# Three conditioning sums later in VectorE's order, in the attention stage of a two-layer decoder

## The edit

VectorE's order takes both remaining low parts directly behind `hc_copied()`, then copies and the first maxima, and puts `ada_mid(1)`, `ada_mid(2)` and `ada_mid(3)` behind them; `scaled(1)`, `maxima(2)` and `cmp_probs(0)` also change places. ScalarE takes the high part of the fourth query piece ahead of the first copy of queries.

```diff
-            weight_high(q0 + 2); inner_tanh_done(); q_half(0); weight_high(q0 + 3); gates_sigmoid(); exps(0)
+            weight_high(q0 + 2); inner_tanh_done(); weight_high(q0 + 3); q_half(0); gates_sigmoid(); exps(0)
             cmp_exps(0); exps(1); q_half(1); copied(0); cmp_turned(0); exps(2); exps(3); copied(1); o_high(0)
...
-            cmp_blocks(); weight_low(q0 + 1); inner_copied(); inner_done(); hc_copied(); ada_mid(1)
-            weight_low(q0 + 2); maxima(0); weight_low(q0 + 3); gates_copied(); k_copied(); scaled(0); ada_mid(2)
-            maxima(1); v_copied(); cmp_shifted(0); maxima(2); cmp_probs(0); scaled(1); ada_mid(3); maxima(3)
+            cmp_blocks(); weight_low(q0 + 1); inner_copied(); inner_done(); hc_copied(); weight_low(q0 + 2)
+            weight_low(q0 + 3); k_copied(); maxima(0); gates_copied(); v_copied(); maxima(1); scaled(0); ada_mid(1)
+            cmp_shifted(0); scaled(1); maxima(2); ada_mid(2); cmp_probs(0); maxima(3); ada_mid(3)
             cmp_shifted(1); scaled(2); scaled(3); o_low(0); maxima(4); maxima(5); piece_low(0); scaled(4); o_low(1)
```

## The program it belongs to

```python
sh1, sc1, gt1, sh2, sc2, gt2 = split(silu(c) @ ada_w[layer] + ada_b[layer], 6)
h = modulate(rms_norm(x, norm_g[layer, 0]), sh1, sc1)
qg = h @ w_qg                                   # queries and gate logits
k_cmp = gelu(flat_k @ k_w1) @ k_w2              # compressed keys; v_cmp likewise
p_c = masked_softmax(q @ k_cmp); o_c = p_c @ v_cmp
p_s = softmax(q @ k_slc); o_s = p_s @ v_slc     # selected blocks
p_w = softmax(q @ k_win); o_w = p_w @ v_win     # window
y = (g0 * o_c + g1 * o_s + g2 * o_w) @ w_o
x = x + gt1 * rms_norm(y, norm_g[layer, 1])
h = modulate(rms_norm(x, norm_g[layer, 2]), sh2, sc2)
```

## Where the time went without the edit

| what | value |
|---|---|
| time, median of 3 (lowest to highest) | 862.16 us (858.97 to 863.49) |
| profiled execution: span | 858.7 us |
| busy: TensorE, VectorE, ScalarE | 795.5, 661.9, 426.5 us |
| chain that ended last: TensorE, VectorE | 55%, 36% |
| low parts, L1128: mean of one | 2206 ns |
| attention, 575 to 600 us: busy TensorE, VectorE, ScalarE | 20.77, 23.32, 19.64 of 25 us |
| VectorE: compressed scores shifted (first half, L1658 to L1661) | 574.63 to 575.92 us |
| TensorE: compressed probabilities turned and unit 3 scored (L2431 to L2393) | 578.89 to 580.71 us |

### One profiled run, no edit

The page is one execution under the profiler, slowest core; times in us unless marked ns, Lnnn a source line. Parts: engine busy times, 40 slices in busy tenths (PEclk is TensorE's granted clock), DMA queues, the critical chain, the costliest instruction groups (busy, mean ns, idle before and its releaser), DMA issues.

```text
span 858.7 us, 18084 instructions
## 1 busy us (share of the span) xinstructions
PE 795.5 (93%) x7660; PEld 693.7 (81%) x7660; DVE 661.9 (77%) x703; ACT 426.5 (50%) x626; POOL 128.5 (15%) x201
## 2 busy tenths in 40 slices
PE   2899999899989998999998989998989999999997
PEld 2699798788867797999997879975667999999975
DVE  5788988999878689999999475499864897555552
ACT  3376823555544644344444554348846544444431
POOL 8710003644621300000000032300000000000000
PEclk9999999999999999999999999999999999999999
DMA  9934244424260869999995467835005387555541
GB/s 350 339 116 152 93 152 152 140 102 128 77 221 3 300 240 364 345 379 375 375 377 211 152 200 218 250 102 196 2 1 184 130 324 243 180 179 184 196 147 50
DMA packets 71839, 170.20 MB, mean 198 GB/s; under 512 B 5432, under 2 KB 6736, under 8 KB 71760
## 3 DMA queue, kind: packets, MB, share of 16 engines
q1 hardware_dynamic: 68784, 160.75, 53.9%
q0 software_dynamic: 2416, 7.15, 3.0%
q10 hardware_dynamic: 560, 1.14, 0.4%
HBM read 166.42 MB, written 1.05 MB: 195 GB/s over the span
## 4 chain that ended last, share of the span: by engine, by line
PE 55%; DVE 36%; ACT 3%; DMA 2%; issue 2%; SPq 0%; DVEq 0%; ACTq 0%
DVE wlo L1128 10%; DVE acc L1519 8%; PE ps L1909 5%; PE ps L1911 5%; PE ps L1913 5%; PE ps L1898 4%; PE ps L1900 4%; PE ps L1901 4%; PE ps L1804 3%; PE ps L1806 2%; PE ps L1807 2%; DVE gt L1097 2%; DMA raw<-in_ada_w_dram 2%; PE ps L1780 2%; PE ps L2016 2%
## 5 line engine op out<-in xcount | busy, mean ns | idle before, releaser
L1128 DVE TENSOR_TENSOR wlo<-raw,whi 128x2048 fp32r<-128x2048 f32 (+1 forms) x98 | 216.1, 2206 | 52.2 <-ACT whi L657 49.9
L657 ACT ACTIVATE whi<-raw 128x2048 fp32r<-128x2048 f32 (+1 forms) x98 | 179.3, 1841 | 150.0 <-DMA raw<-in_mlp_down_dram 86.6
L1898 PE MATMUL ps<-gboth,whi 128*128 128x256 f32 x512 | 145.7, 285 | 4.4 <-ACT gboth L933 2.4
L1900 PE MATMUL ps<-gboth,whi 128*128 128x256 f32 x512 | 145.6, 284 | 0.0
L1901 PE MATMUL ps<-gboth,wlo 128*128 128x256 f32 x512 | 145.6, 284 | 0.0
L1909 PE MATMUL ps<-whi,hidhi 128*128 128x512 f32 x256 | 100.9, 394 | 6.9 <-DVE wlo L1128 6.9
L1898 PEld LDWEIGHTS ps<-gboth,whi 128*128 128x128 f32 x512 | 99.0, 193 | 6.3 <-ACT gboth L933 3.2
L1911 PE MATMUL ps<-whi,hidlo 128*128 128x512 f32 x256 | 99.8, 390 | 0.0
L1913 PE MATMUL ps<-wlo,hidhi 128*128 128x512 f32 x256 | 99.6, 389 | 0.0
L1900 PEld LDWEIGHTS ps<-gboth,whi 128*128 128x128 f32 x512 | 98.9, 193 | 0.3
L1901 PEld LDWEIGHTS ps<-gboth,wlo 128*128 128x128 f32 x512 | 99.0, 193 | 0.0
(11 more groups left out here) (385 smaller groups left out, 1614.3 us busy)
## 6 DMA issues: line engine op xcount, KB each, us to landing
raw<-in_mlp_up_dram SPq DMA_DIRECT2D x32, 1024.0 KB, 6.4
raw<-in_mlp_down_dram SPq DMA_DIRECT2D x32, 1024.0 KB, 5.5
raw<-in_ada_w_dram SPq DMA_DIRECT2D x24, 1024.0 KB, 6.8
late<-in_ada_w_dram SPq DMA_DIRECT2D x24, 1024.0 KB, 9.2
late<-in_kv_ada_w_dram SPq DMA_DIRECT2D x8, 1024.0 KB, 8.1
raw<-in_kv_w_dram SPq DMA_DIRECT2D x6, 1024.0 KB, 6.5
raw<-in_rw_k_dram SPq DMA_DIRECT2D x4, 1024.0 KB, 9.9
raw<-in_rw_r_dram SPq DMA_DIRECT2D x4, 1024.0 KB, 5.0
```

The lines of the kernel that those rows point to most:

```text
L657: ins = sc.activation(whi[i][:, ks, :], raw[i][:, :].rearrange("p (k n) -> p k n", k=4)[:, ks, :], ACT.Copy)
L1128: ins = dv.tensor_tensor(wlo[i][:, ks, :], raw[i][:, :].rearrange("p (k n) -> p k n", k=4)[:, ks, :], whi[i][:, ks, :].bitcast(F32), ALU.s ...
L1898: mm(out_, whi[b][:, k, cols], hi[:, k0 + k, :], start=(first and k == 0 and m % 2 == 0), stop=False, skip_group_check=True)
L1900: mm(out_, whi[b][:, k, cols], lo[:, k0 + k, :], start=False, stop=False, skip_group_check=True)
```

## Forecast, written ahead of the run

VectorE was taken to set the attention stage's end; about 9.5 us of new idle against 6.7 removed puts its later order some 2.5 us back, giving 864.5 us, range 860.8 to 867.0.

## Timing with the edit

Run time stayed within half a per cent, up by 0.38%.

| | time, median (lowest to highest) | profiled execution: span |
|---|---|---|
| before, beside the change | 863.39 us (858.17 to 866.19, 16 runs) | 858.7 us |
| with the change | 865.87 us (863.91 to 870.34, 16 runs) | 863.1 us |

The ratio of after to before is 1.0038, with a 95% interval of 1.0024 to 1.0051. The kernel became slower by about 3.3 us by the ratio (0.0038 of 863.39), or 2.5 us by the medians; both are under 0.5%. A span is not a time: in every run listed with both, the time is 1.7 to 1.8 us above the span.

A forecast was written before the change was run, and what follows sets the result against it.

The forecast's parts named there:

- the early low parts would fill VectorE's wait for the conditioning weights: VectorE, attention stage: two low parts, about 2.2 us each, go into 6.74 us of idle time, on the face winning 4.5 us.
- the third query piece could start only about 1.5 us sooner: TensorE, before 564.22 us: gate products, first scores and turned gates still precede the piece, limiting its gain to about 1.5 us.
- VectorE would wait for the compressed scores: VectorE after sum 1, done by about 568.5 us: waits 2 us for compressed scores ending near 570.4 instead of 571.9.
- the scaling of unit 1 would wait for ScalarE: VectorE behind the shift ending near 571.7 us: waits until 573.9 for ScalarE's compressed and unit 1 exponentials, 2.2 us in all.
- the compressed probabilities would come late: VectorE: scaling 1, maxima 2, compressed probabilities (4.6 us) and sum 2 (2.6) done at 581.1 against 578.84; TensorE idles from 577.
- VectorE would then wait for the scores of unit 3: VectorE before maxima 3: waits while TensorE needs 1.8 us to turn probabilities and score unit 3; maxima 3 end at 584.2.
- the new idle time: VectorE, attention stage: about 9.5 us of new idle exceeds the 6.7 removed, so the order behind runs some 2.5 us later.
- the end of sum 1: VectorE, attention stage: sum 1 done by about 568.5 us, before the wait for the compressed scores.
- the waits for compressed scores and exponentials might shrink to nothing: Strongest way to the other side, VectorE: waits of 2 and 2.2 us vanish as compressed scores come sooner; time about 860.3 us.

## Afterwards

### Why the prediction was right

The main cause: in VectorE's new order the first compressed probabilities (`cmp_probs(0)`) stand behind the scaling of unit 1 (`scaled(1)`) and the second conditioning sum (`ada_mid(2)`), so they reach TensorE 4.3 us after it has finished the fourth query piece. Together with the waits on the way, VectorE idles 10.03 us between the copies of the compressed hidden layer (`hc_copied()`) and the end of the second shift of compressed scores (`cmp_shifted(1)`), where it idled 6.74 us before. With the maxima of unit 2 and the probabilities put ahead of those two again, and all else of the change kept, the kernel took 860.39 us beside 862.39 us before; with the three sums and what stands behind them in their old order, and only the low parts and ScalarE's high part early, it took 859.5 us.

The forecast was 864.5 us, slower by about 2.5 us; the measured median was 865.87 us, against 863.39 us for the kernel before. In the list, "the copy" is the last of `hc_copied()` on VectorE, and the stretch runs from its start to the end of that second shift.

- That the early low parts would fill VectorE's wait for the conditioning weights, and by themselves win about 4.5 us: right. With the old order behind them, and with ScalarE's high part early, they shortened the stretch by 4.0 us and the time by 3.2 us (0.37% of 862.39).
- That the third query piece could start only about 1.5 us sooner, so that VectorE would wait for the compressed scores: right in kind, and a little off in size. Counted from the copy, it started 2.1 us sooner, and the wait was 1.34 us, not 2.
- That the scaling of unit 1 would wait for ScalarE, whose exponentials of that unit stand behind the compressed ones: right, 2.36 us against 2.2. With those two exchanged on ScalarE this wait went. The maxima of unit 1 were done at 564.44 us, yet its exponentials began at 571.20, behind the compressed ones. The Trainium skill (Perfetto Trace Analysis, section Tensor Engine Instruction (MATMUL, LD_WEIGHTS)) says that ScalarE and VectorE take their instructions strictly in order; the trace agrees, with ScalarE idle for 8.10 us ahead of the compressed exponentials, and the others ready for the last 6.45 us of it.
- That the compressed probabilities would come late (forecast 581.1 us, measured 580.4) and leave TensorE idle, and that VectorE would then wait for the scores of unit 3: right, but this wait was mis-sized, 2.91 us against some 1.8. What was left out is TensorE's clock, which fell to half behind the gap of 4.29 us. With the gap filled by products that nothing uses, the clock stayed up and the wait was 1.99 us: the clock's share is about 0.9 us.
- That the new idle time, forecast as 9.5 us against 6.7, would pass to the end: right, in a sum of 10.03 us. Two waits of it, 1.05 us for the compressed keys and 2.37 us for the scores of unit 0, the prediction did not name; they stand only in its instant for the end of sum 1, 568.5 us, which came at 568.22. That the sum fits so well is in part luck: the wait for the compressed scores came out 0.7 us too long in the forecast, the wait for the scores of unit 3 1.1 us too short. The second shift ended 3.17 us later, counted from the copy, and the last low parts of the attention began 2.8 us later by the instants of the traces, 3.2 us counted from the copy.
- That the waits for compressed scores and exponentials might shrink to nothing, and the time end near 860.3 us: this did not happen. Taking away only the second of them, by ScalarE's order, still left 863.85 us beside 862.39.

The forecast held because the waits were followed through each engine's order up to the point where the orders meet again. The wait that was removed is the plain part of such a change; the ones it creates had to be summed with it.

### What to carry to other kernels

Work put into an idle stretch is won only as far as what stands behind it can start: the same two early low parts went with a gain of 3.2 us with the old order behind them, and with a loss of about 3.3 us with the new one. When an engine's order is changed, give the first places to what another engine waits for; here a sum that is needed only after the attention stood ahead of probabilities for which TensorE stood still. Two engines with fixed orders have to be looked at together: the scaling moved ahead on VectorE gained nothing while its exponentials stood behind others on ScalarE. Moving these ahead as well took that wait away and still left the kernel 1.9 us above before.

### What the runs showed of the hardware

TensorE's granted clock fell to 0.50, the lower of its two levels (1.2 GHz), behind a gap of 4.29 us, and in the kernel with the exchanged exponentials behind one of 1.96 us. There the scores of unit 3 (L2389, x4) took 1.84 and 2.08 us instead of 1.13. With products that nothing uses in the gap of 4.29 us it stayed at 1.00. The Trainium skill (TensorE: Matmul & The Clock Gate, section What's actually happening) says that the clock knows only these two levels; the trace agrees, since the stretches show 1.00 or 0.50, and values between only where the clock changed within them.

A short gap does not always bring it. Behind two waits of 0.74 and 1.25 us it fell to 0.50 near 592 us in the kernel with the probabilities ahead, where before, behind the same two waits, it stayed at 1.00. Near the end of the kernel TensorE waits 2.03 us for the low part of the last weights, before and after. Before, its clock stayed at 1.00 there (first fence, the kernel before), and so it did behind the same wait (2.02 to 2.03 us) in the profiles of the four experiments. After, it fell (second fence, the kernel after), and the first norm behind it (L1462) began 4.37 us later than before (844.11 against 839.74), where the gate's row ahead of it (L1315) had been 2.67 us later. These 1.7 us are part of why the profiled spans differ by 4.4 us and the medians of the times by 2.5. Nothing in the change touches this stage; whether other executions of the changed kernel lose them too is not on record.

```profile
830.00:834.00 4.00, 1.97 (x10) 1.33 (x9) 2.87 (x3) 2.58 (x2) 0.00 (x0) 1.00 0.28 110
834.00:842.00 8.00, 8.00 (x37) 6.63 (x36) 3.99 (x3) 1.25 (x4) 0.00 (x0) 1.00 0.01 2
```

```profile
834.00:836.00 2.00, 0.03 (x1) 0.06 (x1) 1.82 (x1) 1.56 (x1) 0.00 (x0) 1.00 0.00 0
836.00:838.00 2.00, 2.00 (x7) 1.62 (x8) 1.54 (x1) 0.35 (x1) 0.00 (x0) 0.78 0.00 0
838.00:840.00 2.00, 2.00 (x6) 1.52 (x6) 1.97 (x2) 0.00 (x0) 0.00 (x0) 0.50 0.04 8
```
